# The recurrence's products of blocks of 16 on 32x32 tiles, and one product replaced by a transpose

## The chip, the cores and the metric

One core of a Trainium2 chip runs the whole program in one launch. The metric is device time in microseconds (us) from the first to the last instruction of an execution, with the little that lies around it; several executions are timed and their median counts. All data are float32.

## The reference, cut to what matters

The program is two layers of a transformer-like block for 256 latent and 256 context tokens (512 rows, model width 1024). Each layer mixes tokens with four groups of heads and then runs a mixture of 64 experts. The change touches one group only, the gated DeltaNet, computed in chunks of 64 tokens for four heads, forwards and backwards:

```
decay = where(tri_incl, exp(gc[i] - gc[j]), 0)
a_mat = where(tri_strict, (kb @ k.T) * decay, 0)          # 64 x 64 per head and chunk
tmat  = triangular_solve(a_mat + eye, eye, lower=True)     # its inverse
u = tmat @ vb;   w = tmat @ (kb * eg)
attn = (q @ k.T) * decay
# scan over the chunks:
v_new = u_i - w_i @ S;   o = qg_i @ S + at_i @ v_new
S = S * exp(gl_i) + kd_i.T @ v_new
```

## The kernel before

The token tiles of 128 rows hold two chunks each (partitions 0 to 63 and 64 to 127), so a layer's recurrence is four steps s, each with two directions d that walk the tiles from opposite ends.
The inverse is built in two stages. `b` holds the part of the 64x64 matrix inside 16x16 diagonal blocks (constant masks `in_f`, `in_b`), `n` the part outside them (`off_f`, `off_b`). Inside the blocks the inverse is (1+b)(1+b^2)(1+b^4)(1+b^8): `b2`, `b4`, `b8` are the squares, `b2t`, `b4t` their transposed twins, and `z1`, `z2`, `z3` are the products that `z` collects. `z` is then applied to `n` (`m`, and `mt`, the same product with the operands in turned roles) and to the right-hand sides (`x0`, 128 columns a head). `m2t`, `x2`, `imt`, `u` and `wt` finish the solution, and `ws0`, `sn0`, `ws1`, `sn1` and `o` are the recurrence proper.

Nothing plans this at run time. Written lists give each engine its order: `PE_SCAN`, `DVE_SCAN`, `ACT_SCAN`, `POOL_SCAN`. A name with `+` belongs to the next step, so steps overlap; every engine runs its list strictly in turn, direction 0 and then direction 1 for each name, and waits with semaphores. `SCAN` says which copies a product waits for, `TAKEN` who must have read a PSUM bank before it is written again (a unit takes the next of four banks of its direction). DVE or ACT copies each product from PSUM to SBUF, 256 columns wide for both halves. All these instructions are written out, without loops.

The matmul calls stand in the tensor program's loop `for s, name in PE_SCAN` (line 1049), recorded through the helper `mm` at line 800. Around the recurrence the order is strict: `gq` transposes come before it, and behind it `stay_busy` matmuls on constants, the output projection, the router and the experts; the expert weights' first load waits for `gdn.end`.

Of the kernel before, what the change touches and what calls it, by code (L numbers as in the profile page):

```python
# [9 lines left out]
ACT = mybir.ActivationFunctionType  # L10
# [5 lines left out]
P = 128  # L16
# [170 lines left out]
def build(nc, io, out, known):  # L187

    with ExitStack() as ctx:
# [27 lines left out]
        def C(name):  # L217
            return cst[:, CO[name][0]:CO[name][1]]
# [284 lines left out]
        def _(sp):  # L503
# [102 lines left out]
            for l in range(DEPTH):  # L606
# [8 lines left out]
                with sp.If(sp.value_load(flags[0:1, l:l + 1], min_val=0, max_val=NE * CODES) > 0):  # L615
# [12 lines left out]
            'b4': [('ACT', 'scan.b2t'), ('DVE', 'scan.b2')], 'b4t': [('ACT', 'scan.b2t')],  # L628
            'z2': [('ACT', 'scan.b4'), ('DVE', 'scan.z1')], 'b8': [('ACT', 'scan.b4t')],
            'z3': [('ACT', 'scan.b8'), ('DVE', 'scan.z2')],  # L630
            'm': [('DVE', 'scan.z3'), ('Pool', 'scan.n')], 'mt': [('DVE', 'scan.z3')],
            'x0': [('Pool', 'scan.rk')],
            'm2t': [('ACT', 'scan.m'), ('ACT', 'scan.mt')],
            'x2': [('ACT', 'scan.x0'), ('DVE', 'scan.m2t')],
# [9 lines left out]
                  'bt': [('ACT', 'scan.bt'), ('DVE', 'scan.z')], 'mt': [('ACT', 'scan.mt'), ('DVE', 'scan.imt')],  # L644
                  'ws0': [('DVE', 'scan.v0')], 'ws1': [('DVE', 'scan.v1')], 'sn0': [('DVE', 'scan.s0')], 'sn1': [('DVE', 'scan.s1')],
                  'o': [('DVE', 'scan.o'), ('ACT', 'scan.o')]}

        def skip_scan(l, s, d, name):

# [11 lines left out]
        def in_turn(first, body, ahead):  # L661

            order = [(0, name) for name in first]
            for s in range(4):
                for name in body:
                    if name[-1] != '+':
                        order.append((s, name))
                    elif s < 3:
# [2 lines left out]
            return order  # L671

        PE_SCAN = in_turn(('rb', 'kk', 'qk', 'bt', 'b2', 'b2t', 'z1', 'b4', 'b4t', 'attt'),
                          ('z2', 'b8', 'rb+', 'z3', 'kk+', 'm', 'mt', 'qk+', 'x0', 'm2t', 'bt+', 'x2', 'b2+', 'u', 'wt', 'b2t+', 'qgt',
                           'ws0', 'z1+', 'sn0', 'b4+', 'ws1', 'b4t+', 'sn1', 'o', 'attt+'), list(SCAN))

        def scan_order(l, d):
# [5 lines left out]
        def scan_free(l, s, d, name):  # L683
# [3 lines left out]
            if at >= 4:  # L687
                a, b = order[at - 4]
                if b == 'o':
# [2 lines left out]
            return [('DVE', 'gc.out', l)]  # L692

        DVE_SCAN = in_turn(('dd', 'big', 'kk', 'kb', 'b', 'z', 'att', 'b2', 'z1'),
                           ('z2', 'dd+', 'big+', 'z3', 'kk+', 'kb+', 'b+', 'imt', 'att+', 'm2t', 'z+', 'x2', 'b2+', 'u', 'v0', 'sdec0', 'z1+',
                            's0', 'v1', 'sdec1', 's1', 'o'),
                           ('dd', 'big', 'kk', 'kb', 'b', 'z', 'att', 'b2', 'z1', 'z2', 'z3', 'imt', 'm2t', 'x2', 'u', 'v0', 'sdec0', 's0',
                            'v1', 'sdec1', 's1', 'o'))
        ACT_SCAN = in_turn(('dec', 'bt', 'b2t', 'b4', 'b4t', 'attt'),
                           ('b8', 'dec+', 'm', 'mt', 'x0', 'bt+', 'wt', 'b2t+', 'qgt', 'b4+', 'b4t+', 'o', 'attt+'),  # L700
                           ('dec', 'bt', 'b2t', 'b4', 'b4t', 'attt', 'b8', 'm', 'mt', 'x0', 'wt', 'qgt', 'o'))
        POOL_SCAN = in_turn(('cum', 'rv', 'rk', 'n', 'qg', 'kdec'),
                            ('cum+', 'n+', 'rv+', 'rk+', 'qg+', 'kdec+'), ('cum', 'rv', 'rk', 'n', 'qg', 'kdec'))
# [94 lines left out]
        def _(pe):  # L798
            def mm(o, a, b, first=True, last=True):
                return pe.matmul(o, a, b, start=first, stop=last)  # L800
# [69 lines left out]
            for l in range(DEPTH):  # L870
# [31 lines left out]
                for u in range(UNITS):  # L902
                    if u >= 4:
                        wait(evac_engine(u), 'proj.out', l, u - 4)
                    if u < 6:
# [3 lines left out]
                        n = scan_tokens(l, u)  # L909
# [139 lines left out]
                for s, name in PE_SCAN:  # L1049
                    if (s, name) == (0, 'kk'):  # L1050
                        wait('ACT', 'gq.out', l, 2)
                        stay_busy(3, 2)
                        wait('ACT', 'gq.out', l, 6)
                        wait('DVE', 'gq.out', l, 7)
                    for d in range(2):
                        i, w = scan_tile(s, d), W[d]
                        if skip_scan(l, s, d, name):
                            continue
                        o = bank[scan_bank(l, s, d, name)]
                        for step in scan_free(l, s, d, name):  # L1060
                            wait(*step)
                        for step in SCAN[name]:
                            wait(step[0], step[1], l, s, d)
                        if name == 'ws0':
                            wait('DVE', 'scan.s1', l, s - 1, d)
                        for h in range(4):
                            for c in range(2):
                                a, b = slice(64 * c, 64 * c + 64), slice(64 * h, 64 * h + 64)
                                tok = slice(P * h + 64 * c, P * h + 64 * c + 64)
                                q, k = GQ[:, i, tok], GK[:, i, tok]  # L1070
                                if name == 'rb':
                                    if h == 0:
                                        last = mm(o[a, 0:256], ones[a, 0:64], w['cum'][a])
                                elif name in ('bt', 'attt', 'qgt'):
                                    last = mm(o[a, b], w[{'bt': 'b', 'attt': 'att', 'qgt': 'qg'}[name]][a, b], C('own')[a])
                                elif name == 'u':
                                    last = mm(o[a, b], w['imt'][a, b], w['x2'][a, P * h:P * h + 64])
                                elif name == 'wt':
                                    last = mm(o[a, b], w['x2'][a, P * h + 64:P * h + P], w['imt'][a, b])
                                elif name in ('ws0', 'ws1'):  # L1080
                                    n = int(name[-1])
                                    if c == half_of(n, d):
                                        last = mm(o[a, b], w['wt'][a, b], state(w, 2 * s + n)[a, b])
                                elif name == 'o':
                                    n = half_of(c, d)
                                    if s > 0 or n > 0:
                                        mm(o[a, b], w['qgt'][a, b], state(w, 2 * s + n)[a, b], True, False)
                                    last = mm(o[a, b], w['attt'][a, b], w['vnew'][a, b], s == 0 and n == 0, True)
                                elif name in ('sn0', 'sn1'):
                                    n = half_of(int(name[-1]), d)  # L1090
                                    t = slice(64 * n, 64 * n + 64)
                                    last = mm(o[a, b], w['kdec'][t, b], w['vnew'][t, b])
                                elif name in ('x0', 'x2'):
                                    x, y = {'x0': ('z', 'r'), 'x2': ('m2t', 'x0')}[name]
                                    last = mm(o[a, P * h:P * h + P], w[x][a, b], w[y][a, P * h:P * h + P])
                                else:
                                    x, y = {'kk': (k, k), 'qk': (q, k), 'b2': ('bt', 'b'), 'b2t': ('b', 'bt'),
                                            'z1': ('b2', 'z'), 'b4': ('b2t', 'b2'), 'b4t': ('b2', 'b2t'), 'z2': ('b4', 'z'),
                                            'b8': ('b4t', 'b4'), 'z3': ('b8', 'z'), 'm': ('z', 'n'), 'mt': ('n', 'z'),
                                            'm2t': ('m', 'mt')}[name]  # L1100
                                    x, y = (v if not isinstance(v, str) else w[v][a, b] for v in (x, y))
                                    last = mm(o[a, b], x, y)
                        last.then_inc(*done('PE', 'scan.' + name, l, s, d))
# [1276 lines left out]
        def _(pool):  # L2380
            def wait(*step):
                pool.wait_ge(*after(*step))
# [23 lines left out]
            for l in range(DEPTH):  # L2406
# [19 lines left out]
                for s, name in POOL_SCAN:  # L2426
                    for d in range(2):
# [15 lines left out]
                        elif name == 'rv':  # L2443
                            if s > 0:

                                wait('PE', 'scan.x0', l, s - 1, d)
                            elif d == 0:
                                wait('ACT', 'gc.ekd', l)
                                tt(BEG, GB, EG).then_inc(*done('Pool', 'scan.beg', l))
                            last = tt(r[:, :, 0:64], v, four(GB[:, i, 4 * d:4 * d + 4]))  # L2450
                        elif name == 'rk':
                            wait('Pool', 'scan.beg', l)
                            last = tt(r[:, :, 64:128], k, four(BEG[:, i, 4 * d:4 * d + 4]))
                        elif name == 'n':
                            wait('DVE', 'scan.kb', l, s, d)
                            if s > 0:
                                wait('PE', 'scan.mt', l, s - 1, d)
                            last = tt(heads(w['n']), heads(w['kd']), C('off_f' if d == 0 else 'off_b').unsqueeze(1).broadcast_to((P, 4, 64)))
                        elif name == 'qg':
                            if s > 0 and not skip_scan(l, s - 1, d, 'qgt'):  # L2460
                                wait('PE', 'scan.qgt', l, s - 1, d)
                            last = tt(w['qg'].rearrange("p (h n) -> p h n", h=4), q, four(EG[:, i, 4 * d:4 * d + 4]))
                        elif name == 'kdec':
                            if s > 0:
                                wait('PE', 'scan.sn1', l, s - 1, d)
                            last = tt(w['kdec'].rearrange("p (h n) -> p h n", h=4), k, four(EKD[:, i, 4 * d:4 * d + 4]))
# [113 lines left out]
```

## Time and profile before

| | |
|---|---|
| time, median of 3 executions | 2208.73 us (2207.04 to 2209.05) |
| the profiled execution: time, span | 2197.04 us, 2195.2 us |
| granted TensorE clock, mean | 0.979 |
| matmul and weight-load instructions | 14104 and 14104 |
| recurrence, layer 0 and layer 1 | about 386 to 497 us and 1451 to 1552 us of the span |

The profile is of one execution, and stands beside its own time: 1.8 us lie around the span. A PE row is one matmul instruction, a PEld row one weight load. "Issue" as the cause of an idle time means that the engine waited for nothing that the profile shows. A granted clock of 1.00 is 2.4 GHz, 0.50 is 1.2 GHz.

### The profile page before, as it was taken

To read this page: it belongs to the slowest core of one execution; us is meant where nothing else is said; L and a number is where in the kernel's file an instruction comes from. 1 tells how busy PE (TensorE), PEld (TensorE's weight loads), DVE (VectorE), ACT (ScalarE), POOL (GpSimd) and SP (SyncE) were. 2 spreads that over 40 slices of the span, in tenths; PEclk is the share of its full clock that TensorE was granted. 3 is DMA by queue.
4 is the path that set the end of the run, shared out by engine and by line. 5 is a ranking of instruction groups with operands and counts; after the bars stand their busy time and mean duration, and the time that the engine had idled before them with its cause. 6 is when DMAs were issued, how large, how long until landed. Compare 5 with 4: busy or idle time off the path is not lost.

```text
span 2195.2 us, 34292 instructions
## 1 busy us (share of the span) xinstructions
PE 2041.1 (93%) x14104; PEld 1156.1 (53%) x14104; DVE 681.9 (31%) x1548; ACT 501.6 (23%) x1141; POOL 277.1 (13%) x323
## 2 busy tenths in 40 slices
PE   6999999999998999999998998999998888899898
PEld 3455567984443444444445666689763333333335
DVE  2032267662561111111113352766361111111113
ACT  2012265432301111111111112734221111111111
POOL 0030000310111111111110000022011111111110
PEclk9999999999999999999999999999999999999999
DMA  9586410001089999999996411100169999999983
GB/s 391 185 277 230 163 39 1 4 4 62 38 361 419 424 424 423 421 413 415 417 400 264 159 35 39 39 3 4 63 266 409 424 416 411 413 406 414 420 343 138
DMA packets 136122, 558.58 MB, mean 254 GB/s; under 512 B 27424, under 2 KB 60925, under 8 KB 85917
## 3 DMA queue, kind: packets, MB, share of 16 engines
q1 hardware_dynamic: 109757, 494.74, 55.7%
q0 software_dynamic: 24192, 38.54, 4.8%
q10 hardware_dynamic: 2016, 23.07, 2.5%
q8 instruction: 115, 1.88, 0.3%
q14 instruction: 42, 0.34, 0.0%
HBM read 556.26 MB, written 46.14 MB: 274 GB/s over the span
## 4 chain that ended last, share of the span: by engine, by line
PE 68%; DMA 20%; DVE 6%; ACT 2%; issue 2%; SPq 2%; ACTq 0%; DVEq 0%; POOLq 0%
PE bank L800 63%; DMA ring<-in_moe_w_up 15%; PE bank L803 5%; DMA arena<-in_moe_w_up 2%; DMA ring<-y_rows 1%; DVE arena L1366 1%; DVE h_t L1366 1%; ACT arena L2061 1%; ACT L2061 1%; DMA arena<-y_rows 1%; DMA ring<-in_w_ada 1%; SPq L589 1%; DVE ring L1366 1%; DVE h_t L1369 1%; ACT arena L2058 0%
## 5 line engine op out<-in xcount | busy, mean ns | idle before, releaser
L800 PE MATMUL bank<-ring,arena 128*64 128x512 f32 (+4 forms) x2688 | 701.4, 511 | 51.1 <-DMA ring<-in_moe_w_up 38.2
L800 PE MATMUL bank<-arena 64*64 64x64 f32 (+6 forms) x5688 | 687.7, 319 | 39.9 <-DMA ring<-in_moe_w_up 13.2
L800 PEld LDWEIGHTS bank<-arena 64*64 64x64 f32 (+4 forms) x5688 | 351.0, 147 | 246.1 <-issue 222.3
L800 PEld LDWEIGHTS bank<-ring,arena 128*64 128x64 f32 (+3 forms) x2688 | 266.2, 149 | 318.5 <-issue 305.4
L2058 ACT ACTIVATE arena<-bank 128x256 f32<-128x256 f32 (+6 forms) x478 | 215.0, 461 | 552.0 <-PE bank L800 382.0
L1366 DVE TENSOR_TENSOR arena<-arena,bank 128x256 f32<-128x256 f32 (+2 forms) x112 | 47.6, 425 | 663.7 <-ACT arena L2061 642.6
L803 PEld LDWEIGHTS bank<-cst,arena 128*128 128x128 f32 (+2 forms) x1214 | 157.7, 177 | 132.9 <-issue 112.7
L803 PE MATMUL bank<-cst,arena 128*128 128x128 f32 (+2 forms) x1214 | 185.2, 289 | 8.3 <-ACT arena L2058 4.2
L800 PE MATMUL bank<-ring,h_t 128*128 128x384 f32 (+5 forms) x704 | 190.9, 427 | 0.0
L2520 POOL DMA_INDIRECT y_rows<-h_t,arena x80 | 80.1, 1001 | 832.4 <-DVE h_t L1984 832.4
L2061 ACT ACTIVATE arena<-bank 128x256 f32<-128x256 f32 (+1 forms) x86 | 33.4, 388 | 636.4 <-PE bank L800 636.4
L800 PEld LDWEIGHTS bank<-ring,h_t 128*128 128x128 f32 x704 | 117.0, 191 | 60.3 <-issue 0.5
L800 PE MATMUL bank<-h_t,ring 128*128 128x512 f32 (+4 forms) x416 | 135.4, 488 | 0.8 <-ACT h_t L2061 0.8
L1984 DVE COPY h_t<-bank 128x512 f32<-128x512 f32 x80 | 55.3, 692 | 228.0 <-PE bank L800 228.0
L800 PE MATMUL bank<-arena,ring 64*64 64x64 f32 (+2 forms) x576 | 114.9, 370 | 2.4 <-ACT arena L2058 1.4
L2058 ACT ACTIVATE h_t<-bank 128x512 f32<-128x512 f32 (+1 forms) x86 | 50.1, 582 | 241.9 <-PE bank L800 241.9
L800 PEld LDWEIGHTS bank<-h_t,ring 128*128 128x128 f32 (+1 forms) x416 | 70.2, 186 | 57.9 <-issue 51.2
L2515 POOL DMA_INDIRECT arena<-h_rows,arena x80 | 81.7, 1022 | 109.2 <-DVE arena L1942 58.8
L800 PE MATMUL bank<-cst 128*128 128x512 f32 x204 | 93.6, 607 | 0.0
L800 PEld LDWEIGHTS bank<-arena,ring 128*128 128x128 f32 (+1 forms) x576 | 70.0, 167 | 44.8 <-issue 37.1
L1483 DVE COPY arena<-bank 128x128 f32<-128x128 f32 (+5 forms) x38 | 11.2, 334 | 182.0 <-PE bank L800 182.0
L1369 DVE SCALAR_TENSOR_TENSOR x_t<-bank,mod,x_t 128x256 f32<-128x256 f32 (+1 forms) x96 | 34.4, 411 | 90.5 <-PE bank L800 90.5
(192 smaller groups left out, 1352.8 us busy)
## 6 DMA issues: line engine op xcount, KB each, us to landing
ring<-in_moe_w_gate SPq DMA_DIRECT2D x78, 1024.0 KB, 16.6
ring<-in_moe_w_up SPq DMA_DIRECT2D x78, 1024.0 KB, 22.1
ring<-in_moe_w_down SPq DMA_DIRECT2D x78, 1024.0 KB, 17.6
arena<-in_moe_w_gate SPq DMA_DIRECT2D x50, 1024.0 KB, 16.0
arena<-in_moe_w_up SPq DMA_DIRECT2D x50, 1024.0 KB, 21.4
arena<-in_moe_w_down SPq DMA_DIRECT2D x50, 1024.0 KB, 16.9
ring<-in_w_ada SPq DMA_DIRECT2D x52, 576.0 KB, 5.3
ring<-in_w_in SPq DMA_DIRECT2D x12, 1152.0 KB, 11.6
```

The lines of the kernel that those rows point to most:

```text
L589: sp.dma_start(gu[:, g], at_e[m][g].rearrange("(p k) n -> p k n", k=KD)).then_inc(st.sem(f'gu{n % SLOTS}_loaded'), 16)
L800: return pe.matmul(o, a, b, start=first, stop=last)
L803: return pe.transpose(o, a, ident[0:a.shape[0], 0:a.shape[0]])
L1366: return dve.tensor_tensor(o, a, b, op)
L1369: return dve.scalar_tensor_tensor(out=o, in0=a, scalar=s, in1=b, op0=op0, op1=op1)
L1483: last = dve.tensor_copy(*piece_views(dst, to, bank[u % 4], at_, n, i))
L1984: dve.tensor_copy(yy[:, r, 0:512], bank[4][:]).then_inc(m_sem(l, 'yy_dve'), 1)
L2058: return act.activation(dst, src, ACT.Copy, scale=factor)
L2061: return act.activation(o, a, f, **kw)
L2515: pool.indirect_dma_start(xg[:, u % RING, :], None, h2_rows, bass.IndirectOffsetOnAxis(ap=TOKI[:, q:q + 1], axis=0), bounds_check=last_tok ...
L2520: pool.indirect_dma_start(y_rows, bass.IndirectOffsetOnAxis(ap=CODI[:, q:q + 1], axis=0), yy[:, u % RING, :], None, bounds_check=last_code ...
```

## The change

Since `b`, its powers and `z` are nonzero only inside 16x16 diagonal blocks, their 64x64 squares hold something only in the two diagonal 32x32 blocks. Eight names (`IN_BLOCKS`: `b2`, `b2t`, `z1`, `b4`, `b4t`, `z2`, `b8`, `z3`) now multiply just those: sixteen calls of 32x32 by 32x32 in a unit, where eight of 64x64 stood. `m` and `x0` read `z` by its 32-blocks too: sixteen calls, 32 rows and 32 weight columns each, with the full 64 or 128 columns streamed. `mt` is no longer the product of `n` and `z` but the transpose of the copied `m`, made by a matmul with the constant `own` (an identity in each half); it therefore waits for ACT's copy of `m` instead of DVE's `z3`, and the three lists are rearranged around it. The PSUM copies still move 64x64 blocks; what the products leave unwritten there is read by nobody.

```diff
-            'm': [('DVE', 'scan.z3'), ('Pool', 'scan.n')], 'mt': [('DVE', 'scan.z3')],
+            'm': [('DVE', 'scan.z3'), ('Pool', 'scan.n')], 'mt': [('ACT', 'scan.m')],
...
+        IN_BLOCKS = {'b2': ('bt', 'b'), 'b2t': ('b', 'bt'), 'z1': ('b2', 'z'), 'b4': ('b2t', 'b2'), 'b4t': ('b2', 'b2t'),
+                     'z2': ('b4', 'z'), 'b8': ('b4t', 'b4'), 'z3': ('b8', 'z')}
...
         PE_SCAN = in_turn(('rb', 'kk', 'qk', 'bt', 'b2', 'b2t', 'z1', 'b4', 'b4t', 'attt'),
-                          ('z2', 'b8', 'rb+', 'z3', 'kk+', 'm', 'mt', 'qk+', 'x0', 'm2t', 'bt+', 'x2', 'b2+', 'u', 'wt', 'b2t+', 'qgt',
+                          ('z2', 'b8', 'rb+', 'z3', 'kk+', 'm', 'x0', 'qk+', 'mt', 'bt+', 'm2t', 'x2', 'b2+', 'u', 'wt', 'b2t+', 'qgt',
                            'ws0', 'z1+', 'sn0', 'b4+', 'ws1', 'b4t+', 'sn1', 'o', 'attt+'), list(SCAN))
...
-                           ('z2', 'dd+', 'big+', 'z3', 'kk+', 'kb+', 'b+', 'imt', 'att+', 'm2t', 'z+', 'x2', 'b2+', 'u', 'v0', 'sdec0', 'z1+',
+                           ('z2', 'dd+', 'big+', 'z3', 'kk+', 'kb+', 'b+', 'att+', 'imt', 'm2t', 'z+', 'x2', 'b2+', 'u', 'v0', 'sdec0', 'z1+',
...
-                           ('b8', 'dec+', 'm', 'mt', 'x0', 'bt+', 'wt', 'b2t+', 'qgt', 'b4+', 'b4t+', 'o', 'attt+'),
+                           ('b8', 'dec+', 'm', 'x0', 'mt', 'bt+', 'wt', 'b2t+', 'qgt', 'b4+', 'b4t+', 'o', 'attt+'),
...
-                                elif name in ('x0', 'x2'):
-                                    x, y = {'x0': ('z', 'r'), 'x2': ('m2t', 'x0')}[name]
-                                    last = mm(o[a, P * h:P * h + P], w[x][a, b], w[y][a, P * h:P * h + P])
+                                elif name == 'x2':
+                                    last = mm(o[a, P * h:P * h + P], w['m2t'][a, b], w['x0'][a, P * h:P * h + P])
+                                elif name in IN_BLOCKS:
+                                    x, y = IN_BLOCKS[name]
+                                    for g in range(0, 64, 32):
+                                        ag, bg = slice(64 * c + g, 64 * c + g + 32), slice(64 * h + g, 64 * h + g + 32)
+                                        last = mm(o[ag, bg], w[x][ag, bg], w[y][ag, bg])
+                                elif name in ('m', 'x0'):
+                                    width, y = (64, 'n') if name == 'm' else (P, 'r')
+                                    for g in range(0, 64, 32):
+                                        ag, bg = slice(64 * c + g, 64 * c + g + 32), slice(64 * h + g, 64 * h + g + 32)
+                                        to = slice(width * h, width * h + width)
+                                        last = mm(o[ag, to], w['z'][ag, bg], w[y][ag, to])
```

Two places of TensorE's order in layer 0 show what moves. A row is a run of equal calls; `x32` counts calls for both directions, the size is that of the result in PSUM, and `arena` and `ring` are the two SBUF buffers in which the recurrence's blocks lie. The first place is the first half of step 0, from `z2` and `b8` on to `b2` of step 1. Before:

```order
L800 MATMUL bank<-arena 64x64 x32
L800 MATMUL bank<-ring,cst 64x256 x4
L800 MATMUL bank<-arena 64x64 x80
L800 MATMUL bank<-ring,arena 64x128 x16
L800 MATMUL bank<-arena 64x64 x16
L800 MATMUL bank<-cst,ring 64x64 x16
L800 MATMUL bank<-ring,arena 64x128 x16
L800 MATMUL bank<-ring 64x64 x16
```

With the change, the same stretch:

```order
L803 MATMUL bank<-arena 32x32 x64
L803 MATMUL bank<-ring,cst 64x256 x4
L803 MATMUL bank<-arena 32x32 x32
L803 MATMUL bank<-arena 64x64 x16
L803 MATMUL bank<-arena 32x64 x32
L803 MATMUL bank<-ring,arena 32x128 x32
L803 MATMUL bank<-arena 64x64 x16
L803 MATMUL bank<-cst,arena 64x64 x16
L803 MATMUL bank<-cst,ring 64x64 x16
L803 MATMUL bank<-arena 64x64 x16
L803 MATMUL bank<-ring,arena 64x128 x16
L803 MATMUL bank<-ring 32x32 x32
```

Before, `z2` and `b8` are the first row, `rb` the second, `z3`, `kk`, `m`, `mt` and `qk` the row of 80, then come `x0`, `m2t`, `bt`, `x2`, `b2`. Now `z2`, `b8`, `z3`, `m`, `x0` and `b2` are twice as many calls, `x0` has moved up behind `m`, `mt` is the row `cst,arena` behind `qk`, and `m2t` stands right before `x2`, with `bt` no longer between them.

The second place is the second half of the step, from `u` on to `o`, and `attt` of step 1. Before:

```order
L800 MATMUL bank<-ring,arena 64x64 x16
L800 MATMUL bank<-arena,ring 64x64 x16
L800 MATMUL bank<-ring 64x64 x16
L800 MATMUL bank<-cst,arena 64x64 x16
L800 MATMUL bank<-arena 64x64 x112
L800 MATMUL bank<-cst,ring 64x64 x16
```

With the change:

```order
L803 MATMUL bank<-ring,arena 64x64 x16
L803 MATMUL bank<-arena,ring 64x64 x16
L803 MATMUL bank<-ring 32x32 x32
L803 MATMUL bank<-cst,arena 64x64 x16
L803 MATMUL bank<-arena 32x32 x32
L803 MATMUL bank<-arena 64x64 x16
L803 MATMUL bank<-arena 32x32 x32
L803 MATMUL bank<-arena 64x64 x8
L803 MATMUL bank<-arena 32x32 x32
L803 MATMUL bank<-arena 64x64 x40
L803 MATMUL bank<-cst,ring 64x64 x16
```

The rows are `u`, `wt`, `b2t` of step 1, `qgt`, and then `z1`, `sn0`, `b4`, `ws1`, `b4t`, `sn1` and `o`, which were one row of 112. The order of the names is the same; `b2t`, `z1`, `b4` and `b4t` of the next step, which lie between the others, are 32 calls of 32x32 each in place of 16 of 64x64.

## Rows read from the trace of the kernel before

**Rows 1.** The page: engines' busy time and instructions, and one DMA queue (packets, MB).
```profile
PE 2041.1 (93%) x14104; PEld 1156.1 (53%) x14104; DVE 681.9 (31%) x1548; ACT 501.6 (23%) x1141; POOL 277.1 (13%) x323
...
q8 instruction: 115, 1.88, 0.3%
```

**Rows 2.** The chain of waits, layer 0's recurrence: start us, us, what.
```profile
386.92 51.15 PE bank L800 x1495
...
441.08 7.34 PE bank L800 x237
```

**Rows 3.** Windows: from:to, length, busy us (instructions) by engine, clock, DMA share, GB/s.
```profile
402.07:427.40 25.33, 25.33 (x782) 25.33 (x780) 15.36 (x40) 11.24 (x27) 7.54 (x13) 1.00 0.02 5
1465.26:1486.92 21.66, 21.66 (x671) 21.22 (x668) 15.63 (x41) 9.13 (x23) 8.36 (x14) 1.00 0.02 4
386.05:481.88 95.83, 93.84 (x2809) 92.51 (x2810) 59.31 (x145) 40.42 (x97) 25.64 (x41) 0.98 0.02 4
1451.21:1540.50 89.29, 87.27 (x2582) 85.25 (x2584) 56.32 (x141) 36.85 (x88) 25.55 (x41) 0.98 0.02 4
```

**Rows 4.** Timeline of PE, layer 0: start us, us, instructions, [idle before <- its cause].
```profile
402.07 1.91 PE L800 MATMUL bank<-ring,arena 64*64 64x128 f32 x31
403.75 1.09 PE L800 MATMUL bank<-arena 64*64 64x64 f32 x31
...
410.23 1.04 PE L800 MATMUL bank<-ring 64*64 64x64 f32 x30
...
411.16 1.04 PE L800 MATMUL bank<-cst,arena 64*64 64x64 f32 x30
```

**Rows 5.** Timeline of PE's weight loads, layer 1.
```profile
1504.24 1.76 PEld L800 LDWEIGHTS bank<-arena 64*64 64x64 f32 x57 [0.95 <-issue]
...
1525.37 3.90 PEld L800 LDWEIGHTS bank<-arena 64*64 64x64 f32 x123 [0.28 <-issue]
1529.60 0.83 PEld L800 LDWEIGHTS bank<-arena 64*64 64x64 f32 x25 [0.34 <-issue]
```

**Rows 6.** Windows between those idle times (PE and PEld counts come first).
```profile
1504.24:1525.37 21.13, 20.89 (x622) 20.52 (x622) 15.42 (x38) 10.10 (x22) 5.51 (x9) 1.00 0.02 5
1525.37:1529.60 4.23, 4.03 (x123) 3.85 (x123) 2.71 (x8) 1.49 (x4) 1.19 (x2) 1.00 0.01 4
```

**Rows 7.** DMA from 1518 to 1538 us, 40 slices of 0.5 us.
```profile
GB/s 0 0 33 0 0 0 0 0 0 33 0 0 0 0 0 0 0 0 33 0 0 0 0 0 0 0 33 0 0 0 0 0 0 0 0 33 0 0 0 0
...
q8 instruction: 5, 0.08, 1.7%
```

**Rows 8.** DMA from 416 to 436 us, 40 slices of 0.5 us.
```profile
GB/s 0 33 0 0 0 0 0 0 0 33 0 0 0 16 0 0 33 0 0 0 0 0 33 0 0 0 0 0 0 0 0 33 0 0 0 0 0 0 0 0
```

**Rows 9.** Groups by form (rows*columns of the tile, moving shape): count, busy us, mean ns.
```profile
L800 PE MATMUL bank<-ring,h_t 128*128 128x384 f32 x416 | 138.7, 488 | 0.0
...
L800 PE MATMUL bank<-ring,cond 128*32 128x384 f32 x512 | 49.9, 514 | 4.9 <-DMA ring<-in_w_ada 4.6 <-ACT x_t L2058 0.3
```

**Rows 10.** Timeline of PE, layer 0, before the recurrence.
```profile
380.77 1.98 PE L800 MATMUL bank<-cst 128*128 128x512 f32 x4
382.69 1.50 PE L800 MATMUL bank<-arena 64*64 64x64 f32 x44
```

**Rows 11.** Timeline of PE, end of layer 0's recurrence.
```profile
490.58 1.14 PE L800 MATMUL bank<-arena 64*64 64x64 f32 x32 [0.33 <-DVE arena L1366]
492.33 0.98 PE L800 MATMUL bank<-arena 64*64 64x64 f32 x16 [0.61 <-DVE arena L1366]
```

**Rows 12.** Windows of 3.4 us in layer 0's recurrence (the clock stands behind POOL).
```profile
384.29:387.70 3.41, 1.94 (x60) 1.72 (x56) 2.91 (x6) 0.44 (x2) 2.91 (x4) 1.00 0.02 5
387.70:391.11 3.41, 3.41 (x68) 3.34 (x65) 1.75 (x5) 0.79 (x3) 2.41 (x5) 0.50 0.02 5
459.40:462.80 3.40, 2.18 (x70) 2.05 (x66) 3.40 (x8) 0.00 (x0) 0.00 (x0) 1.00 0.00 0
462.80:466.20 3.40, 3.40 (x111) 3.39 (x108) 0.60 (x3) 2.30 (x6) 1.11 (x2) 1.00 0.02 5
```

More of the change, by code:

```diff
@@ L1073, in _ @@
                                         last = mm(o[a, 0:256], ones[a, 0:64], w['cum'][a])
-                                elif name in ('bt', 'attt', 'qgt'):
-                                    last = mm(o[a, b], w[{'bt': 'b', 'attt': 'att', 'qgt': 'qg'}[name]][a, b], C('own')[a])
+                                elif name in ('bt', 'attt', 'qgt', 'mt'):
+                                    last = mm(o[a, b], w[{'bt': 'b', 'attt': 'att', 'qgt': 'qg', 'mt': 'm'}[name]][a, b], C('own')[a])
                                 elif name == 'u':
@@ L1092, in _ @@
                                     last = mm(o[a, b], w['kdec'][t, b], w['vnew'][t, b])
-                                elif name in ('x0', 'x2'):
-                                    x, y = {'x0': ('z', 'r'), 'x2': ('m2t', 'x0')}[name]
-                                    last = mm(o[a, P * h:P * h + P], w[x][a, b], w[y][a, P * h:P * h + P])
-                                else:
[L1097 to L1100, printed above, removed]
+                                elif name == 'x2':
[11 more added lines that the diff above has]
+                                        last = mm(o[ag, to], w['z'][ag, bg], w[y][ag, to])
+                                else:
+                                    x, y = {'kk': (k, k), 'qk': (q, k), 'm2t': ('m', 'mt')}[name]
                                     x, y = (v if not isinstance(v, str) else w[v][a, b] for v in (x, y))
@@ L2456, in _ @@
                             if s > 0:
-                                wait('PE', 'scan.mt', l, s - 1, d)
+                                wait('PE', 'scan.m', l, s - 1, d)
                             last = tt(heads(w['n']), heads(w['kd']), C('off_f' if d == 0 else 'off_b').unsqueeze(1).broadcast_to((P, 4, 64)))
```

## The prediction

> **What bounds the kernel now.** I read the page first: TensorE (PE) is busy 93% of the span [rows 1]. That is a mean over stages, so I went to the stage that the change touches. The chain of waits in layer 0's recurrence is PE rows without a break, 51 us from 386.92 and 7.3 us from 441.08 [rows 2]: what PE gains or loses there, the end gains or loses. By windows, a step (402.07 to 427.40) has PE busy for all of its 25.33 us, DVE for 15.4, ACT for 11.2 [rows 3]. The timeline gives the price of a unit pair (both directions, 16 calls, 32 matmul rows): starts lie 0.93 us apart for 64x64 products, 29 ns a row, and about 1.7 us for `x0` with its 128 columns [rows 4].
>
> A busy row doesn't say what sets its pace, so I looked for places where PE stops with nothing to wait for. In layer 1 there are three: its weight loads stand idle for 0.95, 0.28 and 0.34 us, cause "issue", in the middle of a unit [rows 5]. Between the first and the second stop lie 622 matmuls and 622 loads, between the second and the third 123 and 123 [rows 6]: five to one, 249 instructions (PE and PEld together) as the common measure. The page has a DMA queue of kind "instruction" with 115 packets and 1.88 MB for 28208 such instructions [rows 1]: 245 and 16.4 KB a packet. So PE's instructions come in blocks, and the stops stand at the ends of blocks that came late. The DMA slices show when they come: five packets, at 1519.0, 1522.5, 1527.0, 1531.0 and 1535.5, some 4 us apart [rows 7]. The reader should see that a stop ends 2 to 3 us behind a packet (1522.5 and 1525.37), and that the next packet starts only some 2 us after the stop ended. One block is under way at a time, and it is asked for when PE enters the last one it has: a block takes 4.23 us where PE waited for it, 21.13 / 5 and 4.23 [rows 6]. Steps without a stop use (782+780)/249 = 6.27 blocks in 25.33 us and 5.38 in 21.66, 4.04 and 4.03 us a block [rows 3]. The recurrence as it stands is within 5% of what its supply of instructions gives.
>
> The Trainium skill ("Runtime: NRT & Kernel Launch", section "Instruction fetch mechanics") says that instructions are refilled in 16 KiB blocks, the next fetched while the current one runs, and that crossing a block boundary costs little that shows. The trace agrees on the size, 16.4 KB a packet [rows 1]; in this stage it doesn't agree that the crossing is hidden, as the idle times of 0.28 to 0.95 us show [rows 5]. By the rule the time would be that of the first rival below.
>
> **The change, part by part.** *Instructions added.* Ten names go from 8 to 16 calls a unit: 10 x 2 directions x 8 x 4 steps = 640 calls a layer, of two matmuls and two loads each, 2560 instructions. `mt` stays at eight calls; nothing gets fewer.
>
> *PE's own work.* No row shows a 32x32 tile. If the four tiles on the diagonal ran one after the other, 64 rows at 29 ns would make a unit pair 1.86 us. The nearest rows are of 32-column tiles, four side by side: 49.9 / 512 = 97 ns a row against 138.7 / 416 = 333 ns for the same 384 columns on the full array, 0.29 of the time [rows 9]. So tiles do run four at once; 64x64 products have two at once and twice the columns, which puts the new pair at half, 0.47 us. I take that; the eight names then save 8 x 0.46 = 3.7 us a step. `m` and `x0` have twice the rows, four at once in place of two: unchanged, at the other end doubled (+2.6 us).
>
> *Switches between tile sizes.* Eight runs of small tiles in a step make 16 switches. Four full-array rows of 512 columns with a switch before and behind take 382.69 - 380.77 = 1.92 us [rows 10], by the pace of 333 ns for 384 columns 1.78: 0.07 us a switch, 1.1 us a step. The Trainium skill ("TensorEngine Tiling (Array Packing)", section "Tiling Modes") says that a change of tiling mode drains the engine; the trace agrees, with this small price, and no figure of the page enters the sum.
>
> *Waits moved.* `mt` now waits for ACT's copy of `m`, with `x0` and `qk` between as cover. `m2t` stands right before `x2`, which needs DVE's copy of it; only the other direction's `m2t`, 0.47 us, lies between. Behind `x2` queue `b2`, `u`, `wt` on PE and `x2`, `u` on DVE. `z1`, `b4` and `b4t`, the cover between `sn0`, `ws1` and `sn1`, shrink by half. Where one unit alone is the cover, PE waits 0.33 and 0.61 us for DVE [rows 11]; some 0.5 us at `x2` and 0.3 at the three others make 1.4 us a step.
>
> A step's work is thus 25.3 - 3.7 + 1.1 = 22.7 us, or 24.1 with those waits. Its instructions are 1562 + 640 = 2202, 8.84 blocks, 36.5 us at 4.13 us a block. All that was priced so far lies in the time in which PE waits for instructions; without that cover it counts, as in the first rival.
>
> *The sum.* Layer 0 from 386.05 to 481.88 (through the last `x0`) has 5619 instructions, with the change 8179 or 32.85 blocks; the first is there already, 31.85 are waited for. Layer 1 from 1451.21 to 1540.50: 5166 + 2560 = 7726, 31.03 blocks, 30.03 [rows 3]. Behind these stretches stand old units that wait for DVE; they stay. For a block I take 4.13 us, between 4.03 (steps that never stopped: the supply gives at least that) and 4.23 (where PE waited). 31.85 x 4.13 = 131.5 us against 95.8, +35.7; 30.03 x 4.13 = 124.0 against 89.3, +34.7; together +70.4. The added calls bring no waits, so slightly more than 249 of them fit a block: +69. Bounds: the shortest distance of two packets is six slices, 2.5 to 3.5 us [rows 8]; its upper end, 3.5, gives 111.5 and 105.1, +31; the longest is nine slices, 4.5 us [rows 7], and gives 143.3 and 135.1, +93.
>
> *The clock.* PE would stand idle for some 14 of 36.5 us, in pieces. Two stretches with idle PE ended differently: behind 384.29 to 387.70, with PE busy for 1.94 of 3.41 us, the granted clock was 0.50 (1.2 GHz); behind 459.40 to 462.80, busy for 2.18 of 3.40, it stayed at 1.00 [rows 12]. At 0.50 PE made 68 matmul rows in 3.41 us, at 1.00 111. The slower rate stretches 22.7 us to 37, about what the supply takes anyhow, so most of it would hide. It doesn't in the block with `qk`, `mt`, `bt` and `m2t`: 3.7 us becomes 6.1, 2.0 over the supply, 16 us in eight steps. Between 0 and 16 I take 6, since some windows will fall.
>
> 69 + 6 = +75 on the profiled execution's 2197.0, 2272. That execution lies 11.7 us under the median of the runs shown, 2208.7, to which I add the same 75: 2284.
>
> **Rivals.** *Supply isn't the limit* (the faster side): if blocks came quicker once PE asks sooner, PE's work would decide. The point is 25.33 / 8.84 = 2.87 us a block, under which the change wins. At full effect it gains 8 x (3.7 - 1.1 - 1.4), about 10 us: 2199. For it: stops before are few. Against: each stands a block's length from the next, and no two packets there were closer than six slices, about 3 us [rows 8].
>
> *Supply somewhat quicker*: at 3.25 us a block 103.5 and 97.6, +16: 2225. For it: two packets came about so close once [rows 8]. Against: a packet can be early by chance when the one before was late.
>
> *The tiles don't run at once*, so that the change doesn't shorten PE's work: a step would take 25.3 + 7.4 + 2.6 + 1.1 = 36.4 us of work, no more than its supply. The time would be that of the forecast within some us; only the idle times would be gone.
>
> *The clock stays at 0.50* through the recurrences: 2209 + 69 + 16 and the waits that then show (1.4 x 8), 2305.
>
> **How the numbers follow.** Supply-bound as summed, with tiles at once or not: 0.72, 2272 to 2302 its own range. Clock low throughout: 0.10. Supply quicker: 0.08. Supply no limit: 0.10, of which 0.07 faster and 0.03 the same. A change under 0.2% can't be told from none in this kernel. The range runs from 2240 (3.5 us a block) to 2310 and leaves out the two lower rivals. Faster 0.07, same 0.03, slower 0.90.
>
> **What would show it.** Right: both recurrences some 35 us longer; steps of 35 to 38 us; 20 more instruction packets, 135, at about 4 us in the recurrence; idle PE with cause "issue" every 249 instructions, 0.5 to 2.5 us long; small unit pairs of 0.47 us once started. The price of a block is wrong if packets come closer than 3.5 us; the whole argument is wrong if they come under 2.9 us apart or PE never stops in mid unit. Clock rows of 0.50 would show the last term.

## The result and the profile after

The changed kernel takes 2279.77 us (median of 4, 2278.62 to 2283.71) against 2208.89: ratio 1.0325, interval 1.0306 to 1.0344, 71 us slower. The forecast was 2284. The profiled execution took 2279.22 us, span 2277.4.

The page of the changed kernel, engines and instruction queue (beside [rows 1]):

```profile
PE 2072.1 (91%) x16664; PEld 1170.6 (51%) x16664; DVE 686.4 (30%) x1548; ACT 500.7 (22%) x1141; POOL 277.2 (12%) x323
...
q8 instruction: 135, 2.21, 0.4%
```

There are 2560 more matmuls and as many more loads, and 20 more packets, as forecast. PE's share of the span has fallen, although the kernel is slower.

The same stretches of the recurrences as in [rows 3], windows of the changed kernel: layer 0 from `bt` to the `m2t` behind the last `x0`, layer 1 from `bt` to the same place in the last `x2`, with the instructions that the prediction counted (8177 of 8179, and 7726); then one step of each layer, from `x0` to `x0`:

```profile
392.99:525.31 132.32, 109.31 (x4088) 99.23 (x4089) 60.65 (x144) 40.37 (x98) 25.93 (x41) 0.83 0.02 4
1497.63:1623.98 126.35, 101.24 (x3862) 91.74 (x3864) 58.89 (x141) 36.53 (x88) 25.93 (x41) 0.80 0.02 4
412.97:447.65 34.68, 28.82 (x1113) 26.02 (x1105) 16.80 (x43) 10.91 (x28) 7.75 (x13) 0.90 0.02 4
1516.64:1549.47 32.83, 25.03 (x968) 22.74 (x960) 16.66 (x42) 8.38 (x22) 8.14 (x13) 0.83 0.02 4
```

132.3 us stand against 95.8, and 126.4 against 89.3: +36.5 and +37.1. PE is idle for 23.0 and 25.1 us there, before for 2.0 each: 44 of the 74 us. The other 30 are PE busy for longer, 109.3 against 93.8 and 101.2 against 87.3, at a lower clock: the mean granted clock is 0.83 and 0.80, before 0.98. The steps, 25.3 and 21.7 us before, are some 10 us longer.

What PE waited for in the two recurrences (us in all, times, longest):

```profile
PE bank L803 <- issue: 16.8, 18, 2.0
...
PE bank L803 <- issue: 22.9, 18, 2.0
```

That is 39.7 us with the cause "issue"; before it was 1.9. Where it lies, the chain of waits shows (layer 0; start us, us, what):

```profile
422.48 0.55 issue
423.02 3.02 PE bank L803 x111
426.05 1.19 issue
427.23 2.69 PE bank L803 x109
429.92 1.19 issue
431.11 2.84 PE bank L803 x114
433.96 1.13 issue
435.09 5.91 PE bank L803 x158
```

Where [rows 2] had 51 us of PE without a break, PE now works for about 3 us and waits for 1.2, with no semaphore named. The windows between these stops:

```profile
427.23:431.11 3.88, 2.69 (x125) 2.40 (x125) 1.51 (x4) 0.77 (x2) 1.18 (x2) 1.00 0.02 4
431.11:435.09 3.98, 2.85 (x126) 2.55 (x126) 1.51 (x4) 1.06 (x3) 0.00 (x0) 0.63 0.02 4
```

And the DMA slices of 0.5 us from 421 to 441 us:

```profile
GB/s 0 0 0 0 0 0 0 33 0 0 0 0 0 0 0 33 0 0 0 0 0 0 33 0 0 0 0 0 0 0 0 33 0 0 0 0 0 0 0 33
```

250 and 252 instructions from stop to stop, one block. Packets lie in the slices from 424.5, 428.5 and 432 us; the stops end at 427.23, 431.11 and 435.09, 2.6 to 3.1 us behind the start of each packet's slice, and the next slice with a packet begins 0.9 to 1.4 us after the stop has ended. So these two blocks that PE waits for take 3.9 us each, of which PE works for 2.7 to 2.9. In both recurrences 16 single blocks lie between two such stops; they take 3.5 to 4.3 us, 3.9 in the mean.

Where no stop falls into it, a small unit pair is as short as it was meant to be (timeline of PE, layer 0; the 32x32 row is `b2t`, between `wt` and `qgt`):

```profile
459.40 0.75 PE L803 MATMUL bank<-ring 32*32 32x32 f32 x64
460.08 1.15 PE L803 MATMUL bank<-cst,arena 64*64 64x64 f32 x32
```

0.68 us from start to start, with its two changes of tile size, where 64x64 took 0.93 [rows 4]: the tiles do run at once. At the full clock the change has made PE's work shorter, and it has made the kernel slower.

### The profile page after: what moved, and what is told of

Same layout as the page of the kernel before. It is cut to its first block, busy times and chain, and to the rows that moved or that the text cites. A ratio compares the mean times of both kernels' runs of the same rounds, so it can differ in the third digit from the quotient of the medians.

```text
span 2277.4 us, 39418 instructions
## 1 busy us (share of the span) xinstructions
PE 2072.1 (91%) x16664; PEld 1170.6 (51%) x16664; DVE 686.4 (30%) x1548; ACT 500.7 (22%) x1141; POOL 277.2 (12%) x323
## 4 chain that ended last, share of the span: by engine, by line
PE 66%; DMA 20%; DVE 6%; issue 3%; ACT 2%; SPq 2%; ACTq 0%; POOLq 0%; DVEq 0%
PE bank L803 61%; DMA ring<-in_moe_w_up 14%; PE bank L806 5%; DMA arena<-in_moe_w_up 2%; DMA ring<-in_w_ada 2%; DMA arena<-y_rows 1%; DVE h_t L1376 1%; SPq L589 1%; ACT arena L2071 1%; DVE arena L1376 1%; DVE h_t L1379 1%; ACT L2071 1%; ACT arena L2068 0%; DVE arena L1944 0%; DVE arena L1942 0%
## 5 line engine op out<-in xcount | busy, mean ns | idle before, releaser
L803 PE MATMUL bank<-arena 32*32 32x32 f32 (+6 forms) x7224 | 697.8, 302 | 74.7 <-issue 29.7
L803 PE MATMUL bank<-ring,arena 128*64 128x512 f32 (+5 forms) x2944 | 703.8, 495 | 56.0 <-DMA ring<-in_moe_w_up 37.8
L803 PEld LDWEIGHTS bank<-arena 32*32 32x32 f32 (+4 forms) x7224 | 351.0, 143 | 292.4 <-issue 260.6
L803 PEld LDWEIGHTS bank<-ring,arena 128*64 128x64 f32 (+4 forms) x2944 | 268.7, 146 | 322.4 <-issue 309.5
L803 PEld LDWEIGHTS bank<-arena,ring 128*128 128x128 f32 (+1 forms) x576 | 70.4, 170 | 44.8 <-issue 37.1
```

## Experiments

The times of before that stand beside them are 2206.21 us for order_only, half_tiles, thin_5 and thin_10, 2204.51 for twice_small, m_x0_own and turned_c0, and 2205.85 for tail_small, m_x0_small and turned_grouped.

**order_only**: the order and the transposed `mt`, without small calls.

```diff
-    for g in range(0, 64, 32):
-        ag, bg = ...
-        last = mm(o[ag, bg], w[x][ag, bg], w[y][ag, bg])
+    last = mm(o[a, b], w[x][a, b], w[y][a, b])      # m and x0 likewise
```

> The changed kernel with all products of the inverse back on 64x64 calls: what stays of the change is that mt is the transpose of m, with the three orders arranged around it. Instructions per step as before the change, 1562, 6.27 blocks. Supply theory (the time is lost because TensorE's instructions come in blocks of 249 at about 4.1 us): the loss goes, since a step needs 25.3 us of work plus at most 1.4 us of waits against 25.9 us of supply; 2205 to 2220 us, no idle time of cause issue over 1 us in the recurrence beyond those that the kernel before has. Order theory (waiting for the transposed product costs the 70 us): over 2240 us, and idle TensorE in front of m2t and x2 with ACT or DVE as the cause.

Measured: 2208.38 us, ratio 1.0008 (0.999 to 1.0026). Order and transpose cost nothing that can be told from no change. The loss is in the small calls.

**half_tiles**: small calls, old number of calls. It leaves out half of the small products and the product with `z`.

```diff
-    for g in range(0, 64, 32):
+    for g in (0,):
...
-        last = mm(o[ag, to], w['z'][ag, bg], w[y][ag, to])
+    last = mm(o[a, to], C('own')[a], w[y][a, to])
```

> The changed kernel with only the first 32-block of each 64 in the eight names of the inverse's powers (half of their products is left out), and with m and x0 multiplied by the constant identity instead of z, in 64x64 calls (the product with z is left out). All changes between tile sizes and all waits stay, the number of calls is that of before the change. Supply theory: 1562 instructions a step, 6.27 blocks, about 25.9 us a step against 24.1 of work; 2200 to 2217 us. Tile theory (the 32x32 calls or the changes between tile sizes cost more than taken, some 9 us a step): the changes are all there and half of the small calls, so at least half the loss stays, 2245 us or more, and TensorE shows long busy rows at the 32x32 groups, not idle times.

Measured: 2223.11 us, ratio 1.0088 (1.0066 to 1.011), +17. It is outside what either theory gave: most of the loss goes with the number of calls, but not all. Waiting with the cause "issue" makes up 0.4 us of its layer 0 and 5.6 of its layer 1 (order_only: 0.4 and 1.9). Windows of its layer 0 show what else there is (the clock stands behind POOL):

```profile
396.40:399.80 3.40, 2.56 (x89) 2.33 (x91) 2.54 (x6) 0.77 (x2) 3.40 (x7) 0.94 0.00 0
399.80:403.20 3.40, 3.22 (x113) 3.05 (x111) 1.67 (x5) 1.92 (x6) 1.11 (x2) 0.50 0.02 5
403.00:409.00 6.00, 6.00 (x121) 4.61 (x117) 1.42 (x4) 2.08 (x6) 0.00 (x0) 0.50 0.01 3
409.00:415.00 6.00, 6.00 (x113) 5.94 (x111) 4.87 (x11) 1.52 (x4) 1.56 (x2) 0.50 0.01 3
```

The clock fell to 0.50 (1.2 GHz) behind the first stretch, which had idle PE, and stayed there for 15 us while PE was busy with small units and others: some 7 us lost at half speed. Over its layer 0, 396.87 to 511.90 us, the mean clock is 0.88. The kernel before has 0.98 in that stage [rows 3], so by these rows the clock can account for most of what layer 0 has of the 17 us; what made it stay low was not tried.

**thin_5** and **thin_10**: extra calls on the kernel before.

```diff
+    if name in ('b2', 'z1', 'b4', 'z2', 'z3'):      # thin_10: all ten names
+        mm(o[a, 64 * h:64 * h + 8], x, y[:, 0:8])
     last = mm(o[a, b], x, y)
```

> The kernel before with a second, thin call (8 columns, overwritten by the real one) ahead of each call of five names (b2, z1, b4, z2, z3): 320 calls a layer, 1280 more instructions, no 32x32 tile, no other order, no added wait. Supply theory: layer 0 has 6899 instructions, 27.7 blocks of which 26.7 are waited for, 110.3 us against 95.8; layer 1 6446, 25.9, 24.9, 102.8 against 89.3; together +28, 2237 us (2225 to 2250), with idle times of cause issue every 249 instructions. Work theory (TensorE's own work sets the time): the same instructions with 8 of 64 columns cost at most half a unit, 5 names x 0.46 us x 8 steps, at most +18, and no idle times of cause issue.

> As thin_5, with the thin call ahead of the calls of all ten names (m and x0 too): 640 calls a layer and 2560 instructions more, exactly as many as the change adds. Supply theory: as the changed kernel, 2279 us within 10, recurrences some 35 us longer than before the change each, instruction packets 4 us apart there, 135 in all. Work theory: at most +37, 2246 us.

Measured: 2240.09 us, ratio 1.0152 (1.0132 to 1.0172), and 2283.95, 1.0344 (1.0305 to 1.0383). The second is the time of the changed kernel, as the supply theory had it, but the trace does not bear that reading out. The timeline of PE (thin_10; each row mixes thin and full calls, half and half):

```profile
402.72 5.81 PE L800 MATMUL bank<-arena 64*64 64x8 f32 x192
408.32 1.15 PE L800 MATMUL bank<-cst,ring 64*64 64x64 f32 x32
```

192 rows take 5.6 us, 29 ns each: a row of 8 columns takes as long as one of 64. There are no stops of cause issue. Ten names x 0.93 us x 8 steps make +74 of PE's own work, near the +78 measured: the work theory's "at most half a unit" was wrong, the supply theory's number came out by luck, and these two runs do not tell the theories apart. They do give a bound: from 401.2 to 523.6 us, 122.4 us, the instruction queue brought

```profile
q8 instruction: 32, 0.52, 1.9%
```

32 packets, 3.9 us apart, and PE did not wait once. So the supply can keep up with a block in 3.9 us, and the 4.03 us of the old steps was PE's own pace.

**twice_small**: calls that cost PE little, twice.

```diff
+        mm(o[ag, bg], w[x][ag, bg], w[y][ag, bg])
         last = mm(o[ag, bg], w[x][ag, bg], w[y][ag, bg])
```

> The changed kernel with every 32x32 call of the eight names made twice (the second overwrites the first with the same values): 256 calls, 1024 instructions a step more, no other wait or change between tile sizes. A small call is cheap for TensorE (the pair of 64 rows ran in 0.6 us between two stops) and as dear as any other for the supply, which the thin calls were not: they took TensorE as long as full ones. Supply theory: 16.45 more blocks a layer at the 4.03 us that the changed kernel shows, +66 a layer, +133, about 2410 us (2390 to 2430), 33 more instruction packets, most of the added time idle with cause issue. Work theory: 8 names x 8 steps x 0.5 us, +32, 2312 us.

Measured: 2391.17 us, ratio 1.0823 (1.0787 to 1.0858): 187 us above before, where the changed kernel stands 71 above; 116 us more, at the low end of what the supply theory gave, where PE's work at the full clock gives 32. The packets are 167. In time this is the run that tells the theories apart. Its weight loads in layer 0 (timeline):

```profile
452.02 1.35 PEld L803 LDWEIGHTS bank<-cst,arena 64*64 64x64 f32 x22 [1.95 <-issue]
...
471.67 1.35 PEld L803 LDWEIGHTS bank<-arena 32*32 32x32 f32 x127 [1.29 <-issue]
474.96 1.12 PEld L803 LDWEIGHTS bank<-arena 32*32 32x32 f32 x65 [1.95 <-issue]
```

From 471.67 to 474.96 127 loads with their matmuls, a block, take 3.29 us, of which the loads are idle for 1.95. All added blocks together cost 116 / 32.9 = 3.5 us each: the supply can be somewhat quicker than 3.9, but it stays above the 2.9 at which the first rival would have won.

One part of the expectation missed: the added time is not mostly idle. By the two pages PE is busy for 86.6 us more than in the changed kernel (2158.7 against 2072.1), at a lower mean clock (0.934 against 0.958), so the 32 us are not all that PE's rows took. That the supply still set the pace is seen in windows of blocks that end with a stop, one at half clock and the one above:

```profile
409.66:413.09 3.43, 2.23 (x126) 2.14 (x126) 0.42 (x1) 0.38 (x1) 0.00 (x0) 0.50 0.02 5
471.67:474.96 3.29, 1.43 (x127) 1.35 (x127) 0.42 (x1) 0.00 (x0) 0.00 (x0) 1.00 0.03 7
```

PE works longer at the half clock and waits less; the block takes nearly as long.

**m_x0_own**: 512 instructions a layer less, PE's work nearly the same. It leaves out the product with `z`.

```diff
-    for g in range(0, 64, 32): ... last = mm(o[ag, to], w['z'][ag, bg], w[y][ag, to])
+    last = mm(o[a, to], C('own')[a], w[y][a, to])
```

> The changed kernel with m and x0 in 64x64 calls again, multiplied by the constant identity instead of z (the product with z is left out): TensorE's own time for them stays (twice the rows two at once instead of four), 128 calls, 512 instructions a layer go. Supply theory: 2.06 blocks a layer at 4.03 us, -16.6 us, 2263 us (2255 to 2270). Work or tile theory: the eight names keep their small calls and the changes between sizes, 2280 us within 5.

Measured: 2262.52 us, ratio 1.0261 (1.0234 to 1.0288), 17 us under the changed kernel; each measured against its own runs of before it is 13 us (+58 and +71), 3.1 us for each of the 4.1 blocks taken away, or 4.2 by the 17. As the supply theory had it, and outside the 5 us of the other. That small calls do not make `x0` much dearer for PE itself shows in the timeline of m_x0_small (below), where no stop falls into it:

```profile
432.12 1.96 PE L803 MATMUL bank<-ring,arena 32*32 32x128 f32 x63
```

63 rows in 1.96 us, where 31 of the old size took 1.91 [rows 4].

**tail_small** and **m_x0_small**: fewer names with small calls.

```diff
-    elif name in IN_BLOCKS:
+    elif name in IN_BLOCKS and name not in ('z2', 'b8', 'z3'):   # m_x0_small: all eight
+        last = mm(o[a, b], w[x][a, b], w[y][a, b])
```

> The changed kernel with small calls for z2, b8, z3, m and x0 alone (b2, b2t, z1, b4, b4t are 64x64 again): 320 calls, 1280 instructions a layer more than before the change, 26.7 and 24.9 blocks to wait for. Supply theory at 3.95 us a block (the stopped blocks of the changed kernel): 105.5 us against 95.8 and 98.3 against 89.3, +19, and 2 for the order, 2228 us (2218 to 2240). Work theory: three names a step get cheaper by 0.3 us each, 2201 to 2208 us, no stops in mid unit.

> The changed kernel with small calls for m and x0 alone: 128 calls, 512 instructions a layer more than before the change, 23.6 blocks to wait for in layer 0. Supply theory: 23.6 x 3.95 = 93.3 us against 95.8 of TensorE's own work, so the supply is just covered and nothing is lost: 2205 to 2216 us. If every added instruction cost its share of a block at 4.1 us wherever it stands: +17, 2223 us.

Measured: 2248.69 us, ratio 1.0182 (1.014 to 1.0223), and 2215.36, 1.0042 (1.0027 to 1.0057). The second lies at the upper end of what was expected, but its +9.5 us are clear of the noise: "nothing is lost" does not hold, and the full price of each block, +17, does not either. The first is a miss, 20 us above, since the expectation set the supply of a whole layer against its work. Two windows of tail_small, `z2` to `x0` with small calls and then old units alone, show why that is no fair sum:

```profile
406.19:417.53 11.34, 8.10 (x383) 6.76 (x380) 5.36 (x15) 3.89 (x10) 3.27 (x5) 1.00 0.02 4
422.71:435.48 12.77, 12.77 (x422) 12.59 (x418) 6.72 (x18) 4.94 (x13) 3.51 (x6) 1.00 0.02 5
```

In the first, 763 instructions, 3.06 blocks, take 3.7 us each, and PE is idle for 3.2 us. In the second PE is busy throughout, and 840 instructions, 3.37 blocks, take 3.8 us each of its own work. The supply is not needed faster there. Nor is much stored up ahead where it could be: in the changed kernel PE uses two blocks in 33 us before layer 0's recurrence, and stops 4.7 us into it (a window, and the stop in the chain of waits):

```profile
360.00:392.99 32.99, 28.64 (x251) 22.05 (x247) 23.33 (x69) 16.27 (x60) 4.95 (x9) 1.00 0.01 2
...
397.72 1.49 issue
```

So a block costs about the longer of the two, its supply or its work, and slack in one does not pay for many others. With that, 10.3 added blocks make +38 to +39 at the 3.7 and 3.8 us of tail_small's rows, and +42 at the old steps' 4.04; measured +43. This is worked out behind the result and rests on these rows.

**turned_c0** and **turned_grouped**: fewer instructions, on the kernel before.

```diff
-    last = mm(o[a, b], w[...][a, b], C('own')[a])
+    last = (pe.transpose if c == 0 else mm)(o[a, b], w[...][a, b], C('own')[a])
...
-    for h in range(4): for c in range(2):
+    for h, c in ((n % 4, n // 4) for n in range(8)):       # turned_grouped, these three names: all of c = 0 first
```

> The kernel before with the products by the constant identity (bt, attt, qgt) made as transposes of one load and one matmul where the result lies at partition 0, the first half of each unit: 24 calls a step with two instructions less, 1514 instead of 1562, 6.08 blocks. If TensorE's pace here is that of its instructions (the thin calls took as long as full ones), a unit pair takes 0.70 instead of 0.93 us and a step loses 0.7 us: -5.6 us, ratio 0.9975. If the second half's products set the unit's pace, nothing: ratio 1.000 within 0.001.

> As turned_c0 (bt, attt, qgt as transposes in the first half of each unit, on the kernel before), but with a unit's four transposes in a row and then its four products, not in alternation. If each change between a transpose and a product costs, as the 0.43 us a pair in turned_c0 suggest: two changes a unit instead of eight, a unit pair 1.2 to 1.6 us instead of 3.4, 2212 to 2222 us. If the transpose itself is slow at this size: 2260 us or more, as turned_c0.

Measured: 2267.08 us, ratio 1.029 (1.026 to 1.032), a plain miss, and 2220.17, 1.0067 (1.0041 to 1.0094), as expected of a price for each change. Timeline of PE in turned_c0 (L1075 the transposes):

```profile
409.81 0.24 PE L1075 MATMUL bank<-cst,ring 64*64 64x64 f32 x1
409.98 0.33 PE L800 MATMUL bank<-cst,ring 64*64 64x64 f32 x2
410.24 0.24 PE L1075 MATMUL bank<-cst,ring 64*64 64x64 f32 x1
```

And in turned_grouped, a unit pair and the start of the unit behind it:

```profile
411.85 0.41 PE L1075 MATMUL bank<-cst,ring 64*64 64x64 f32 x4
412.19 0.68 PE L800 MATMUL bank<-cst,ring 64*64 64x64 f32 x8
412.80 0.41 PE L1075 MATMUL bank<-cst,ring 64*64 64x64 f32 x4
413.14 0.50 PE L800 MATMUL bank<-cst,ring 64*64 64x64 f32 x5
413.43 0.32 PE L800 MATMUL bank<-ring,arena 64*64 64x128 f32 x1
```

In alternation a transpose and a product of two rows take 0.43 us, and a pair of units has eight of them: 3.4 us in place of 0.93. In groups the pair takes 1.6 us, from 411.85 to 413.43. This way to fewer instructions is not free either, and no kernel here beats the one before.

The runs with added instructions together, each against before: 4.1 blocks +9.5 us (m_x0_small), 10.3 blocks +43 (tail_small), 16.4 blocks +58 (m_x0_own), 20.6 blocks +71 (the change), 53.5 blocks +187 (twice_small). From the second on 3.4 to 4.2 us a block.

## Why the prediction was right, point by point

**The supply of instructions sets the pace.** Right, and shown: by the stops every 250 instructions, as long from stop to stop at half clock as at full, by twice_small, where PE's work at the full clock gives 32 of 116 us, and by m_x0_own. The Trainium skill's rule ("Runtime: NRT & Kernel Launch", section "Instruction fetch mechanics") that crossing a block boundary is mostly hidden does not hold in this stage: the measured stops are 0.3 to 2 us long, and the measurement decides.

**PE's own work.** Right in kind: 0.68 us a small pair with its two changes of size, where 0.47 + 0.14 = 0.61 was taken.

**Waits moved.** 1.4 us a step were allowed for. By order_only, +2 us in all and within its interval of nothing, those at `x2` cost less. It keeps `z1`, `b4` and `b4t` long, so it does not test the shorter cover behind `sn0`, `ws1` and `sn1`; half_tiles has that, and PE waits for DVE and ACT for 7.1 us in its layer 0 against 5.1 in order_only.

**The sum.** 131.5 us were forecast for layer 0 and 124.0 for layer 1; measured 132.3 and 126.4. The total is right, but two terms of it were mis-sized and offset each other, so that it came within 5 us is partly luck. *The price of a block*: 4.13 us was taken; stopped blocks measure 3.9 in the mean. By the prediction's own sign the price was wrong, too: two packets lie some 3.3 us apart (412.4 and 415.7 us). The lower bound, 4.03 from steps that never stopped, was no measure of the supply but of PE's work. At 3.9 the two stretches take 31.85 x 3.9 = 124 and 30.03 x 3.9 = 117 us. *The clock*: the other 8 and 9 us are blocks that take longer than their supply. 6 us were allowed for the clock; it was at 0.50 far more than that implies, 0.83 and 0.80 in the mean, and half_tiles loses 17 us with few waits for instructions. Three windows of the changed kernel show what hides and what does not:

```profile
1506.98:1510.91 3.93, 1.92 (x126) 1.79 (x126) 0.85 (x2) 0.77 (x2) 0.00 (x0) 0.50 0.02 4
466.69:479.56 12.87, 11.50 (x376) 10.88 (x377) 3.96 (x10) 2.68 (x7) 2.32 (x4) 0.62 0.02 4
487.32:495.39 8.07, 6.07 (x208) 5.68 (x208) 6.22 (x12) 1.53 (x4) 1.62 (x3) 1.00 0.02 4
```

The first is one block at half clock: 3.93 us, as long as a stopped block at full. The second, mostly at half clock, has PE busy for 11.5 of 12.9 us and takes 4.3 us a block. The third, at full clock, takes 4.8 us a block; its longest wait is 1.9 us for DVE. So most of the slow time lies under the supply, as argued, but not all. How the 17 us divide between the clock and the waits for DVE and ACT stays open: no run held the clock.

**The steps** of 35 to 38 us came out at 34.7 and 32.8, a little short, which is the lower price of a block.

**The base.** The profiled executions differ by 82 us, the medians by 71. The recurrence of layer 0 begins 6.9 us later than in the profile of before (387.70 instead of 380.77 for the four rows of 512 columns in [rows 10]), where nothing was changed: the profiled execution of before was a quick one, as the prediction noted, and the rise is rightly set on the median.

**The rivals.** Supply no limit would have needed blocks under 2.87 us; the shortest block above took 3.29. The tiles do run at once. Neither of the supply's cheaper cases came. The clock did not stay at 0.50 throughout: 0.83 and 0.80.

## What to carry to other kernels

Count instructions as well as work: in the stretches of small matmul calls here PE got some 250 instructions per 3.5 to 3.9 us, so a call of four cost at least 56 to 63 ns however small, and making the calls smaller and more numerous gained nothing below that. Such a loss does not show as idle time alone: where the granted clock is lower, PE's rows take longer and fill part of the wait. Look for it in the profile before the change: idle times of cause "issue" in mid unit, a common measure of 249 instructions between them, and packets of the instruction queue spaced evenly. Set supply against work block by block, not over a stage, since by these rows slack in one block pays for few behind it.

## What the runs showed of the hardware that was not expected

- A 64x64 matmul row takes 29 ns with 8 columns as with 64 (thin_10: 192 rows, 5.6 us).
- A transpose next to products on 64x64 tiles costs far more than its row: 0.43 us for one transpose and two matmul rows, where three rows of products take 0.09. The Trainium skill ("TensorEngine Tiling (Array Packing)", section "Restrictions") says that transposes of float32 and tiling by columns exclude each other; the runs agree with it only in that each change between the two cost time, 3.4 us a pair of units in alternation and 1.6 in groups.
- The granted clock can stay at 0.50 while PE has no idle time at all: in half_tiles from 403 to 415 us, and for 37 us in thin_10's layer 1, in a stretch of thin and full calls:

```profile
1495.70:1533.10 37.40, 37.40 (x669) 36.90 (x667) 8.37 (x21) 5.47 (x15) 3.65 (x6) 0.50 0.01 3
```
